# A hybrid attention and expert layer on one core: the planner's weights for ranking and score jobs raised, so that gathers are strewn differently among the work

## The chip, the cores and the metric

The kernel runs on one core of a Trainium2 chip. The metric is device time in microseconds, the median of several runs; lower is better. TensorE multiplies matrices, VectorE and ScalarE do elementwise work and reductions, POOL (GpSimd) issues the gathers and SP (SyncE) the other transfers. All of them run their own instruction streams and wait for each other by semaphores.

## The reference, cut to what matters

One layer over 1024 tokens of width 1024. Three branches (differential attention, gated linear attention "GLA", attention to a memory of 256 tokens) are projected, gated, merged and added to `x`. Then comes a product-key expert layer, and it is this part that the change concerns:

```
def _peer(xn, w_q, sub_keys, expert_u, expert_v):
    ...
    def block(xb):                                  # 128 tokens
        q = (xb @ w_q).reshape(T, H, 2, PEER_QDIM // 2)
        s = jnp.einsum('thpc,pnc->thpn', q, sub_keys).astype(jnp.float32)
        top_s, top_i = lax.top_k(s, K)              # scores: 16 of 128, for 8 heads x 2
        cand_s = top_s[:, :, 0, :, None] + top_s[:, :, 1, None, :]
        ...
        best_s, best_j = lax.top_k(cand_s.reshape(T, H, K * K), K)   # ranking
        idx = jnp.take_along_axis(cand_i.reshape(T, H, K * K), best_j, axis=-1)
        g = jax.nn.softmax(best_s, axis=-1)
        u = expert_u[idx]                           # 8 x 16 rows per token
        v = expert_v[idx]
        act = jax.nn.gelu(jnp.einsum('thkd,td->thk', u, xb).astype(jnp.float32), approximate=False)
        return jnp.einsum('thk,thkd->td', (g * act).astype(xb.dtype), v)
```

Each token picks 128 of 16384 experts, each with a row of `u` and a row of `v` (1024 floats each). All is float32.

## The kernel before

The 1024 tokens are taken in four steps of 256 (two tiles of 128). A step `n` runs, in this order on every engine: memory attention (jobs GG, GL, XQ, XQT, XS, XPT, XO), differential attention (S, WT, OV), GLA (GQK, GV, KD, AT, GO, SU), the merge (GR, OT, six gate products GATE with six branch products BR), the output product (WO), the score stage (X2T, four query products WQ, four score jobs SC, and XT of the next step) and the ranking. The ranking of a tile `t` is cut into six parts, `("R", n, t, 0..5)`, all on VectorE, and between them stand the products K, V, Q of the next step with their transposes KT and QT. At its end a tile's expert indices `idx` and weights `gw` are known (`route_done`).

The expert rows of step `n` are fetched while step `n + 1` is computed. `u` and `v` lie side by side in `peer_uv`, so a gather (`gather`, line 632) brings 128 rows of 8 KB: for 64 tokens twice, one pair `c` of gathers being two of them. A step has 256 gathers or 128 pairs. The rows land in a ring of buffers: 11 `rowbuf` tiles, parts of `kv` that are not yet or no longer needed, and for the last step W. POOL issues gathers in order, each as soon as the pair that had its buffer has been added (`rows_added`).

One pair of gathers is used up in four places:
- VectorE, `dot` (line 1608): two products with the token rows, 128x1024 each, summed.
- ScalarE, `gelu` (line 1205): one small activation, with a load of its table if another function came before.
- VectorE, `weigh` (line 1618): two diagonal tiles from activation and weight.
- TensorE, `add` (line 930): four matmuls that sum the weighted `v` rows in PSUM (`acc`); in the trace each of them shows as two. It releases the buffers.

Where the pairs stand is a planner's matter. Each job has a weight in the table `SPAN`. `spread()` takes the jobs from one step's first pick (the first part of the ranking of tile 1 in step 1, the last part of it in later steps) to the next, and gives each job a share of the 128 pairs in proportion to its weight. Every engine calls `picks.upto(job)` at the job's place and emits the pairs due by then, so the same pairs stand at the same jobs on all three engines. The 128 pairs of a step are fixed; a larger weight for some jobs takes pairs from all others. The last step's pairs (128 but one) stand alone at the end.

SP's stream loads weight blocks of 512 KB into five slots `W`, stores the normed tokens of a step (`x<-arena`, line 606), loads them back in another layout as `xr` (line 579) before it goes on with the weights of WQ, and loads the next `x`.

Of the kernel before, what the change touches and what calls it, by code (L numbers as in the profile page):

```python
# [257 lines left out]
def kv_released(n):  # L258
# [5 lines left out]


SPAN = {"GQK": 14, "QT": 1, "GG": 2, "GL": 2, "XQ": 14, "XQT": 3, "XS": 3, "XPT": 3, "XO": 3, "S": 3.3, "WT": 1, "OV": 3, "GV": 16, "KD": 3,
        "AT": 5, "GO": 2, "SU": 2, "GR": 14, "OT": 3, "GATE": 15, "BR": 8, "WO": 14, "X2T": 4, "WQ": 15, "SC": 5, "XT": 2,
        "K": 14, "V": 14, "Q": 14, "KT": 1, "R": 6}
BEFORE, SINCE = {}, {}
LAST_RANK = 1  # L270

# [1442 lines left out]
```

How the kernel before makes its waits and increments, by code:

```python
        def claim(eng, job):  # L496
            b, n = PLACE[job]
            if n:
                eng.wait_ge(bank_free[b], n)
            return bank[b], bank_full[b]
# [44 lines left out]
        @block.sync  # L545
# [7 lines left out]
            def load_blocks(last_job):  # L553
                end = max(i for i, block in enumerate(W_BLOCKS) if block[2] == last_job) + 1
                for i in range(loaded[0], end):
                    kind, col, job, (how, part) = W_BLOCKS[i]
                    if i >= W_SLOTS:
                        _, _, was, (was_how, was_part) = W_BLOCKS[i - W_SLOTS]
                        if was_part + 1 == W_PARTS[was_how]:
                            sp.wait_ge(*filled(was))
                        else:
                            sp.wait_ge(w_part_used, W_EARLY.index((was, was_part)) + 1)
                    dst = W[:, i % W_SLOTS, :]
                    sp.dma_start(dst, a["w_blocks"][W_STORED[kind, col, (how, part)]]).then_inc(w_in[i % W_SLOTS], 16)
                loaded[0] = end
# [5 lines left out]
            def load_xr(n, t):  # L572
                if n > 1:
                    sp.wait_ge(y_out, 16 * (NT * (n - 2) + t + 1))
                sp.wait_ge(x2_out[t], 16 * n)
                for j in range(2):
                    for h in range(2):
                        sp.dma_start(xr[HP * h:HP * (h + 1), t, j, :], x2_halves[NT * (n - 1) + t, j]).then_inc(xr_in[t], 16)
# [40 lines left out]
                    sp.dma_start(dist, a["dist"]).then_inc(dist_in, 16)  # L620
                load_xr(n, 1)
            sp.wait_ge(y_out, 16 * SEQ // P)
```

## Time and profile before

| | us |
|---|---|
| median of three runs | 3629.3 |
| lowest and highest | 3623.42, 3632.75 |
| span of the profiled execution | 3632.4 |

| engine | busy us (share of the span) |
|---|---|
| TensorE matmul | 2841.3 (78%) |
| VectorE | 2218.7 (61%) |
| ScalarE | 694.2 (19%) |
| POOL | 1164.0 (32%) |

The DMA queue of the gathers moved 1078.00 MB, that of SP 224.01 MB. The page cuts the span into 40 slices of 91 us; the rows further below are the stretch tables (busy time of each engine in a stage), single stretches of the timeline, and waits. The borders of the stages are the starts of their first matmuls on TensorE. A mean over the span says little here, since the stages have different limits.

### The profile page before, as it was taken

The page shows a single profiled execution, that of the slowest core. Times are in us where ns is not written, and L with a number is a line of the kernel's source. Part 1 is how long each engine was busy: PE and PEld are TensorE (multiplying, and loading weights), DVE is VectorE, ACT ScalarE, POOL GpSimd, SP SyncE. Part 2 cuts the span into 40 slices and gives each one's busy share as a digit, 9 for nine tenths or more (in the row PEclk, how much of TensorE's full clock was granted, in tenths as well). Part 3 has the DMA queues.
Part 4 walks back from the last instruction along what each step waited for, and adds up shares of the span by engine and source line. Part 5 has one row for each costly group of instructions (what it writes and reads, how often), then busy time and mean ns, then how long its engine had stood idle before and what let it go on. Part 6 is the DMA issues. An engine that isn't in the chain of part 4 may idle for free.

```text
span 3632.4 us, 31956 instructions
## 1 busy us (share of the span) xinstructions
PE 2841.3 (78%) x11208; PEld 1447.1 (40%) x11208; DVE 2218.7 (61%) x5619; ACT 694.2 (19%) x1257; POOL 1164.0 (32%) x1036
## 2 busy tenths in 40 slices
PE   8889867799987867899988767899987645555555
PEld 3567632356644313446635213455544311111111
DVE  1231276875545896875555886775554996666665
ACT  2220113621111114521111114522111000000000
POOL 0000013443332343443323243343332355444442
PEclk9999987899998988999998879899999877777777
DMA  5324559999999999999999999999999889999998
GB/s 169 105 95 151 174 200 377 377 406 424 418 425 357 388 374 372 384 421 421 418 417 371 381 368 380 364 380 425 419 425 401 370 342 400 427 427 420 427 426 338
DMA packets 212016, 1304.05 MB, mean 359 GB/s; under 512 B 25216, under 2 KB 25744, under 8 KB 80272
## 3 DMA queue, kind: packets, MB, share of 16 engines
q0 software_dynamic: 148608, 1078.00, 72.4%
q1 hardware_dynamic: 63248, 224.01, 16.8%
q8 instruction: 89, 1.46, 0.2%
q14 instruction: 71, 0.58, 0.0%
HBM read 1288.28 MB, written 13.63 MB: 358 GB/s over the span
## 4 chain that ended last, share of the span: by engine, by line
PE 47%; DMA 23%; DVE 22%; ACT 5%; issue 4%; SPq 0%; POOL 0%; POOLq 0%; DVEq 0%; ACTq 0%
PE bank L681 13%; PE acc L930 12%; PE bank L667 10%; DMA rowbuf<-in_peer_uv,idx 10%; DMA kv<-in_peer_uv,idx 7%; DVE rowbuf L1608 7%; PE bank L890 4%; DVE arena L1484 2%; DVE diag L1618 2%; DMA x<-arena 2%; DMA W<-in_w_blocks 2%; DMA W<-in_peer_uv,idx 2%; DVE arena L1481 2%; PE bank L815 1%; DVE arena L1490 1%
## 5 line engine op out<-in xcount | busy, mean ns | idle before, releaser
L632 POOL DMA_INDIRECT rowbuf<-in_peer_uv,idx x884 | 1006.1, 1138 | 2224.9 <-PE acc L930 1560.6
L930 PE MATMUL acc<-rowbuf,diag 128*64 128x512 f32 x3536 | 1066.1, 700 | 413.9 <-DVE diag L1618 403.0
L1608 DVE CUSTOM_DVE_ANT_0 rowbuf<-rowbuf,xr 128x1024 f32<-128x1024 f32 x884 | 1060.1, 1222 | 304.5 <-DMA rowbuf<-in_peer_uv,idx 303.9
L930 PEld LDWEIGHTS acc<-rowbuf,diag 128*64 128x64 f32 x3536 | 257.1, 153 | 1031.3 <-DVE diag L1618 550.4
L1205 ACT ACTIVATE acts<-dots 128x2 f32<-128x2 f32 x512 | 104.1, 203 | 2265.2 <-DVE dots L1608 2185.5
L1618 DVE TENSOR_SCALAR diag<-consts,acts,gw 128x64 f32<-128x64 f32 x1024 | 287.2, 347 | 298.6 <-ACT acts L1205 137.1
L681 PE MATMUL bank<-xnT,W 128*128 128x256 f32 x1600 | 367.9, 386 | 0.0
L667 PE MATMUL bank<-W,xnT 128*128 128x512 f32 x736 | 338.4, 610 | 0.5 <-ACT kv L985 0.5
L681 PEld LDWEIGHTS bank<-xnT,W 128*128 128x128 f32 x1600 | 301.4, 192 | 87.7 <-issue 48.7
L681 PE MATMUL bank<-arena,W 128*128 128x256 f32 x1024 | 248.7, 402 | 61.3 <-DMA W<-in_w_blocks 60.2
L930 PE MATMUL acc<-kv,diag 128*64 128x512 f32 x440 | 191.7, 747 | 75.6 <-DVE diag L1618 75.6
L681 PEld LDWEIGHTS bank<-arena,W 128*128 128x128 f32 x1024 | 202.4, 201 | 118.6 <-issue 88.2
L667 PEld LDWEIGHTS bank<-W,xnT 128*128 128x128 f32 x736 | 138.0, 194 | 193.9 <-issue 192.8
L1608 DVE CUSTOM_DVE_ANT_0 kv<-kv,xr 128x1024 f32<-128x1024 f32 x110 | 134.1, 1224 | 64.0 <-DMA kv<-in_peer_uv,idx 62.7
L632 POOL DMA_INDIRECT kv<-in_peer_uv,idx x110 | 117.8, 1071 | 143.7 <-PE acc L930 122.3
L1205 ACT ACT_TABLE_LOAD x101 | 129.6, 1283 | 10.4 <-DVE dots L1608 8.7
L667 PE MATMUL bank<-W,arena 128*128 128x512 f32 x256 | 119.5, 617 | 14.9 <-DVE arena L1462 14.9
L1481 DVE MAX8 arena<-arena 128x8 f32<-128x128 f32 (+1 forms) x384 | 76.8, 273 | 85.7 <-ACT arena L985 84.6
L890 PE MATMUL bank<-arena,W 128*128 128x256 f32 x512 | 120.1, 388 | 6.3 <-DMA W<-in_w_blocks 6.3
L890 PEld LDWEIGHTS bank<-arena,W 128*128 128x128 f32 x512 | 96.0, 192 | 40.6 <-issue 28.4
L985 ACT ACTIVATE arena<-bank 128x1024 f32<-128x1024 f32 (+7 forms) x92 | 79.5, 867 | 153.8 <-PE bank L681 91.9
L930 PEld LDWEIGHTS acc<-kv,diag 128*64 128x64 f32 x440 | 44.1, 159 | 156.2 <-DVE diag L1618 110.1
(190 smaller groups left out, 2343.2 us busy)
## 6 DMA issues: line engine op xcount, KB each, us to landing
W<-in_w_blocks SPq DMA_DIRECT2D x360, 512.0 KB
rowbuf<-in_peer_uv,idx POOLq DMA_INDIRECT x884
xs<-in_x SPq DMA_DIRECT2D x16, 512.0 KB, 10.2
xr<-x SPq DMA_DIRECT2D x32, 256.0 KB
out_y<-xs SPq DMA_DIRECT2D x8, 512.0 KB
x<-arena SPq DMA_DIRECT2D x8, 512.0 KB, 25.7
out_y<-xr POOLq DMA_DIRECT2D x8, 512.0 KB, 18.0
xs<-memory SPq DMA_DIRECT2D x3, 1024.0 KB
```

The lines of the kernel that those rows point to most:

```text
L632: pool.indirect_dma_start(rows[SLOT[g]], None, a["peer_uv"], bass.IndirectOffsetOnAxis(ap=idx[:, at // NB, at % NB:at % NB + 1], axis=0)). ...
L667: mm = pe.matmul(ps[:, t * HALF:(t + 1) * HALF], out_of[:, 2 * part + k, t * P:(t + 1) * P], w[:, k, :], start=part == 0 and k == 0, stop= ...
L681: mm = pe.matmul(ps[:, c * T:(c + 1) * T], w[:, k, :], rhs[:, k, :], start=k == 0, stop=k == KC - 1)
L815: mm = pe.matmul(ps[:, 0:P], wT[:, k * P:(k + 1) * P], kv[:, k, 1, h * DA_V:(h + 1) * DA_V], start=k == 0, stop=k == nb - 1)
L890: mm = pe.matmul(ps[:, c * T:(c + 1) * T], w[:, k, (c % 2) * P:(c % 2 + 1) * P], oT[b][:, k, :], start=k == 0, stop=k == 3)
L930: mm = pe.matmul(acc[HP * j:HP * (j + 1), h * HALF:(h + 1) * HALF], diag[:, c % DIAGS, j, :], v[:, D + h * HALF:D + (h + 1) * HALF], start ...
L985: act.activation(dst, view(job, *shape), ACT.Copy, **scale).then_inc(free_sem(job), 1)
L1205: act.activation(acts[:, c % QS, :], dots[:, c % QS, :], ACT.Gelu).then_inc(gelu_done, 1)
L1481: ins = dve.max(b[:, s], v)
L1484: ins = dve.max_index(w[:, s], b[:, s], v)
L1608: dve.tensor_tensor_reduce(out=u, in0=u, in1=xr[:, t, j, :], scale=1.0, scalar=0.0, op0=ALU.mult, op1=ALU.add, accum_out=dots[:, c % QS, j ...
L1618: ins = dve.tensor_scalar(diag[:, c % DIAGS, j, :], ident2, acts[:, c % QS, j:j + 1], gw[:, c // PAIRS % NT, at + j:at + j + 1], ALU.mult, ...
```

## The change

Two numbers of the planner's table: the weight of a score job goes from 5 to 8, that of a ranking part from 6 to 14. The computation is the same.

```diff
--- before.py
+++ after.py
@@ -264,8 +264,8 @@
-        "AT": 5, "GO": 2, "SU": 2, "GR": 14, "OT": 3, "GATE": 15, "BR": 8, "WO": 14, "X2T": 4, "WQ": 15, "SC": 5, "XT": 2,
-        "K": 14, "V": 14, "Q": 14, "KT": 1, "R": 6}
+        "AT": 5, "GO": 2, "SU": 2, "GR": 14, "OT": 3, "GATE": 15, "BR": 8, "WO": 14, "X2T": 4, "WQ": 15, "SC": 8, "XT": 2,
+        "K": 14, "V": 14, "Q": 14, "KT": 1, "R": 14}
```

Worked out from `spread()` with the two tables, the pairs that each stage emits are (before, after):

| stage | step 1 | step 2 | step 3 | step 4 |
|---|---|---|---|---|
| memory attention | | 9, 7 | 8, 7 | 9, 8 |
| differential attention | | 17, 14 | 19, 16 | 21, 17 |
| GLA | | 13, 10 | 13, 11 | 14, 12 |
| merge | | 33, 26 | 35, 30 | 38, 32 |
| output product | | 6, 5 | 6, 5 | 7, 5 |
| score stage | | 19, 18 | 21, 19 | 22, 21 |
| ranking, with K, V, Q | 7, 14 | 25, 36 | 26, 40 | 17, 32 |

On VectorE, in the ranking of tile 0 of step 4, between the first two halves of the comparison (lines 1570 and 1572), there were two pairs:

```order
L1572 TENSOR_REDUCE bf<-arena 128x64
L1618 TENSOR_SCALAR diag<-consts,acts,gw 128x64 x2
L1608 ISA rowbuf,dots<-rowbuf,xr 128x1024
L1608 ISA dots 128x1
L1608 ISA rowbuf,dots<-rowbuf,xr 128x1024
L1608 ISA dots 128x1
L1618 TENSOR_SCALAR diag<-consts,acts,gw 128x64 x2
L1608 ISA rowbuf,dots<-rowbuf,xr 128x1024
L1608 ISA dots 128x1
L1608 ISA rowbuf,dots<-rowbuf,xr 128x1024
L1608 ISA dots 128x1
L1570 TENSOR_TENSOR arena<-bf,arena 128x1024
```

In the changed kernel there are three, a third `weigh` with its two dots (the first pair's rows are left out here, they are as above):

```order
L1618 TENSOR_SCALAR diag<-consts,acts,gw 128x64 x2
L1608 ISA rowbuf,dots<-rowbuf,xr 128x1024
L1608 ISA dots 128x1
L1608 ISA rowbuf,dots<-rowbuf,xr 128x1024
L1608 ISA dots 128x1
L1618 TENSOR_SCALAR diag<-consts,acts,gw 128x64 x2
L1608 ISA rowbuf,dots<-rowbuf,xr 128x1024
L1608 ISA dots 128x1
L1608 ISA rowbuf,dots<-rowbuf,xr 128x1024
L1608 ISA dots 128x1
L1570 TENSOR_TENSOR arena<-bf,arena 128x1024
```

So two diagonals and two dots more stand between two pieces of ranking there.

On TensorE, in the merge of step 4, the last gate product (line 681) and the last branch product (line 890) held five pairs' adds (line 930; a row `x4` of line 930 is one pair):

```order
L681 MATMUL bank<-xnT,W 128x256 x8
L930 MATMUL acc<-rowbuf,diag 64x512 x4
L681 MATMUL bank<-xnT,W 128x256 x8
L930 MATMUL acc<-rowbuf,diag 64x512 x4
L681 MATMUL bank<-xnT,W 128x256 x8
L930 MATMUL acc<-rowbuf,diag 64x512 x4
L681 MATMUL bank<-xnT,W 128x256 x8
L930 MATMUL acc<-rowbuf,diag 64x512 x4
L890 MATMUL bank<-bf,W 128x256 x12
L930 MATMUL acc<-rowbuf,diag 64x512 x4
L890 MATMUL bank<-bf,W 128x256 x4
```

The same two products in the changed kernel:

```order
L681 MATMUL bank<-xnT,W 128x256 x8
L930 MATMUL acc<-rowbuf,diag 64x512 x4
L681 MATMUL bank<-xnT,W 128x256 x8
L930 MATMUL acc<-rowbuf,diag 64x512 x4
L681 MATMUL bank<-xnT,W 128x256 x16
L930 MATMUL acc<-rowbuf,diag 64x512 x4
L890 MATMUL bank<-bf,W 128x256 x4
L930 MATMUL acc<-rowbuf,diag 64x512 x4
L890 MATMUL bank<-bf,W 128x256 x12
```

One pair has left: four remain, and 16 matmuls of a product follow each other where an add stood between.

## Rows read from the trace of the kernel before

**Rows 1.** The page's 40 slices of 91 us: what DMA moved, GB/s.

```profile
GB/s 169 105 95 151 174 200 377 377 406 424 418 425 357 388 374 372 384 421 421 418 417 371 381 368 380 364 380 425 419 425 401 370 342 400 427 427 420 427 426 338
```

**Rows 2.** Stretches: us, busy us by engine, clock, DMA share, GB/s; rankings, last stretch.

```profile
core 0: us, PE busy (x) PEld busy (x) DVE busy (x) ACT busy (x) POOL busy (x), PEclk, DMA share, GB/s
531.73:576.66 44.93, 19.51 (x55) 4.76 (x53) 43.49 (x140) 5.46 (x12) 14.85 (x13) 0.65 1.01 427
...
1201.08:1357.65 156.57, 108.33 (x314) 35.64 (x313) 142.12 (x467) 22.56 (x44) 53.71 (x49) 0.84 0.92 374
...
2007.30:2177.75 170.45, 114.89 (x323) 36.57 (x321) 149.29 (x490) 23.88 (x47) 56.91 (x51) 0.81 0.91 371
...
2881.20:3003.00 121.80, 53.49 (x153) 12.62 (x152) 116.61 (x386) 10.29 (x25) 53.36 (x45) 0.72 0.82 328
3003.00:3632.40 629.40, 351.49 (x1008) 77.93 (x1008) 382.96 (x754) 25.56 (x126) 263.68 (x239) 0.77 0.99 409
```

**Rows 3.** The same table: merge and output product of steps 2, 3, 4.

```profile
806.90:1017.75 210.85, 207.96 (x890) 130.57 (x888) 114.37 (x219) 36.38 (x59) 73.53 (x68) 1.00 1.02 422
1017.75:1055.80 38.05, 38.05 (x106) 14.15 (x107) 18.93 (x37) 1.22 (x6) 13.52 (x12) 1.00 1.01 424
...
1600.90:1823.60 222.70, 215.00 (x907) 132.47 (x905) 120.88 (x233) 37.68 (x63) 80.21 (x73) 0.98 1.01 419
1823.60:1865.30 41.70, 41.70 (x114) 14.78 (x114) 18.61 (x37) 1.22 (x6) 13.09 (x12) 0.96 1.01 426
...
2447.30:2692.20 244.90, 223.47 (x932) 135.38 (x929) 133.57 (x251) 38.18 (x66) 86.86 (x78) 0.96 1.02 423
2692.20:2735.90 43.70, 43.70 (x122) 15.46 (x124) 21.71 (x43) 1.42 (x7) 14.97 (x14) 0.97 1.01 425
```

**Rows 4.** The same: memory attention, differential attention of step 3; GLA of step 4.

```profile
576.66:643.74 67.08, 52.65 (x190) 25.15 (x188) 36.06 (x72) 25.08 (x46) 20.19 (x17) 0.86 0.89 339
...
1427.70:1528.40 100.70, 77.06 (x343) 36.83 (x342) 78.50 (x187) 55.83 (x84) 43.39 (x38) 0.90 0.97 398
...
2372.90:2447.30 74.40, 71.59 (x438) 39.30 (x437) 58.10 (x115) 19.47 (x32) 34.82 (x28) 0.98 1.00 400
```

**Rows 5.** The same table: score stages of steps 2, 3 and 4.

```profile
1055.80:1201.08 145.28, 114.10 (x513) 73.13 (x513) 78.95 (x261) 24.60 (x43) 43.34 (x39) 0.87 0.97 382
...
1865.30:2007.30 142.00, 115.05 (x522) 72.82 (x522) 81.11 (x255) 23.77 (x43) 43.70 (x41) 0.89 0.97 385
...
2735.90:2881.20 145.30, 116.61 (x514) 71.71 (x514) 95.72 (x331) 18.08 (x38) 48.16 (x45) 0.91 1.00 404
```

**Rows 6.** Waits in the merge of step 4: us in total, times, longest.

```profile
DVE rowbuf L1608 <- DMA rowbuf<-in_peer_uv,idx: 83.3, 58, 3.6
```

**Rows 7.** The chain of waits in step 2's score stage: start, us, what.

```profile
1062.59 25.67 DMA x<-arena
...
1090.75 25.08 DMA W<-in_w_blocks
...
1125.94 1.87 PE acc L930 x8
```

**Rows 8.** Timeline of VectorE, two pairs on end: start, us, what, idle before.

```profile
3003.18 0.70 DVE L1618 TENSOR_SCALAR diag<-consts,acts,gw 128x64 f32<-128x64 f32 x2 [0.27 <-ACT acts L1205]
...
3006.27 0.54 DVE L1618 TENSOR_SCALAR diag<-consts,acts,gw 128x64 f32<-128x64 f32 x2 [0.27 <-ACT acts L1205]
```

**Rows 9.** Timeline of POOL: the first gather of all.

```profile
516.21 1.16 POOL L632 DMA_INDIRECT rowbuf<-in_peer_uv,idx  x1 [515.75 <-DVE gw L1595]
```

**Rows 10.** The chain in step 3's differential attention, shares by engine and line.

```profile
by line: DVE rowbuf L1608 27.3%; PE bank L815 14.9%; DVE bank L1377 9.2%; issue 8.9%; DVE diag L1618 6.9%; ACT L1118 6.4%; ACT arena L985 5.2%; ACT arena L1118 4.6%; PE acc L930 3.6%; PE bank L803 2.9%; DVE kv L1608 2.3%; DVE arena L1392 2.
```

**Rows 11.** Transfers to and from the stored tokens `x`: time to landing.

```profile
DMA to landing us min/median/max: 6.6/25.7/28.2
```

**Rows 12.** POOL's gathers in the merge and ranking of step 4: count, busy, mean ns.

```profile
L632 POOL DMA_INDIRECT rowbuf<-in_peer_uv,idx x77 | 85.8, 1115 | 151.5 <-PE acc L930 139.7 <-issue 11.9
...
L632 POOL DMA_INDIRECT rowbuf<-in_peer_uv,idx x35 | 44.0, 1256 | 61.9 <-PE acc L930 54.9 <-issue 7.0
```

## The prediction

> **What bounds the kernel now.** I read the bytes first. In the page's 40 slices the GB/s line stands between 342 and 427 from slice 7 to the last but one, with 427 as a lid that it meets again and again [rows 1]; the last 629 us, where pairs of gathers run alone, ran at 409 with the DMA engines 0.99 busy [rows 2]. A gather brings 128 rows of 8 KB, 1.049 MB, so at 427 GB/s it takes 2.46 us and a pair 4.91 us. DMA is the floor of the whole, and the question is in which stages it is not kept full.
>
> The table by stage answers that [rows 2 to 5]. One step (256 tokens) goes through seven stages, and the pairs of the step before are strewn among them. Three kinds of stage are to be seen. In the merge stage TensorE is busy 207.96 of 210.85 us in step 2, at full clock, and DMA runs at 422 GB/s; in step 4, with five pairs more, the stage lasts 244.90 us, TensorE is busy 223.47 only, DMA stays at 423, and VectorE waits 83.3 us for rows to land [rows 3, 6]. So that stage is bound by TensorE in step 2 and by DMA in step 4. In the ranking VectorE is busy 142.12 of 156.57, 149.29 of 170.45 and 116.61 of 121.80 us, and DMA drops to 374, 371 and 328 GB/s [rows 2]: VectorE is the bound there and the gathers' buffers stand full. Memory attention and differential attention are chains that pass between engines, at 339 to 398 GB/s [rows 4]. The score stage, 142 to 145 us [rows 5], holds two waits in a row: in step 2 the store of the normed tokens takes 25.67 us to land, and TensorE then waits for weight blocks until the end of a DMA piece of 25.08 us [rows 7].
>
> **What the change moves.** Of the plan's pairs, 47 go into the rankings: 7 into the first one, then 11, 14 and 15 (the table in the section on the change). They come out of memory attention (4), differential attention (10), GLA (7), merge (18), output product (4) and score stage (4). No instruction is added or removed, no wait is added, and each queue keeps the order of its own work. What moves with a pair is two dots and two diagonals on VectorE, one GELU on ScalarE, the adds on TensorE, and, because a buffer is free only when its pair has been added, the next two gathers on POOL's queue. The score jobs get a larger weight but not more pairs, since the ranking's weight outgrows it: the score stage loses one or two per step. So half of the change's title is not what the order shows; the ranking half is.
>
> **Cost in the rankings.** Two pairs on end start 3.09 us apart on VectorE (3003.18 and 3006.27), of which 0.27 us is the wait for the GELU [rows 8]. VectorE has hardly any idle time there, so each pair is on the path: 47 x 3.1 = 146 us. The lower end is 2.83 us each (the 0.27 us hidden), 133 us. The upper end is the bytes: 4.91 us each, 231 us. Which one holds is seen in step 3: 170.45 us at 371 GB/s are 63.2 MB [rows 2]; with 14 pairs more 92.6 MB, which need 217 us at 427, where VectorE's sum is 170 + 43 = 214. The two meet. In step 2 it is 58.6 + 23.1 = 81.7 MB, 191 us, against 157 + 34 = 191; in step 4 71.4 MB, 167 us, against 122 + 47 = 168; in the first ranking DMA is at 427 already, and the 15 pairs dotted by its end need 30 x 2.46 = 74 us from the first gather, which goes out at 516.21, 16 us ahead of the window [rows 9], against 16 + 45 + 22 = 83 us by VectorE. The buffers that are full when a ranking begins cover the difference, so I take VectorE's price and add 3 us for step 3: 149 us.
>
> **Savings elsewhere.** *Merge.* A pair's adds take 1.87 us of TensorE [rows 7]. Step 2 is TensorE's: 7 x 1.87 = 13 us. Step 3 lasts 222.70 us with 35 pairs; with 30, TensorE's floor, taken from step 2's 210.85 less 3 x 1.87, is 205: 17 us. Step 4: the floor for 32 pairs is 209, and its 103.6 MB (244.90 us at 423 GB/s) less 12.6 MB need 213 at 427, so 32 us. Together 62 [rows 3]. At the least the three merges give 18 x 1.87 = 34, at the most 18 x 4.91 = 88. *Output product.* 38.05 us with 6 pairs in step 2 becomes 36.2 with 5, and the 41.70 and 43.70 of the others come down to the same: 2 + 5.5 + 7.5 = 15 [rows 3]. *GLA* is TensorE's, busy 71.59 of 74.40 [rows 4]: 7 x 1.87 = 13. *Differential attention.* In the chain of step 3 the dots have 27.3 + 2.3%, the diagonals 6.9%, the adds 3.6% [rows 10], 40 us of 100.70 for 18 pairs, 2.2 us each; a part of the 6.4% of ScalarE's table loads falls with a pair as well. I take 2.5, between 1.87 and 3.1: 25 us for ten. *Memory attention* the same, four pairs: 10. *Score stage.* Four pairs x 1.87 = 7.5. Then the two waits: at the end of the merge the gathers are queued in front of the store, since DMA was the bound. With TensorE as the bound there the queue is shorter. The least landing time of such a store is 6.6 us [rows 11], so between 0 and 19 us per step can go; I take two gathers fewer ahead, 4.9 us per step, 15 in three. The last stretch, 629.40 us, keeps its pairs, and the ranking ahead of it delivers as many bytes as its pairs eat, so it starts with as many rows landed as before: 0.
>
> Sum of the savings: 62 + 15 + 13 + 25 + 10 + 7.5 + 15 = 147.5, against 149 of cost. **Forecast: no change that can be measured.** The sum is made against the profiled execution, whose span is 3632.4 us; the median of the runs shown is 3629.3, 0.1% below, and I give that, 3629.
>
> What lies under this balance: a pair moved from a TensorE-bound place (1.87) or a chain (2.5) to the ranking (3.1) loses about one microsecond; a pair moved from a DMA-bound place (4.91) wins nearly two. About 14 pairs are of the second kind, all in steps 3 and 4, the rest of the first.
>
> **A rule against the change.** POOL's time for a gather is 1115 ns on average in the merge of step 4 and 1256 in the ranking of step 4 [rows 12]: at the worst 0.14 us longer where VectorE is busiest. The Trainium skill, "SBUF — State Buffer", section "SBUF: two separate sides", says that a VectorE operation in a two-port mode shuts GpSimd out of the port through which it writes descriptors, so that gathers issued by POOL look stalled; by that, the rankings are the worst place for more of them. The row of step 4 bears it out in size only a little. As a mechanism of this kernel: 94 gathers x 0.14 = 13 us, if they lay on the path, 3642; but POOL is busy 53.36 of 121.80 us there [rows 2], so I give it 0.04, within the slower case.
>
> **The rivals.**
> *Faster, by the queue.* If the merge and output stages leave no gathers queued, the store lands in about 6.6 us and not in 25.67, 19 us in each of three steps, 57 against the 15 counted: 3587; half of that, 3608, is what I would expect of this case. For it: the DMA engines are 0.97 to 1.00 busy in the score stages [rows 5], so a landing of 25.67 us, four times the least, is time in the queue. Against it: the output product still asks for five pairs and eight weight blocks, 14.7 MB in 36 us, 408 GB/s, and the store stands behind weight blocks of its own queue too.
> *Slower, by two bounds in one place.* The merge of step 4 shows what a stage does where an engine and DMA are both near full: it lasts 10% longer than TensorE is busy [rows 3]. The rankings after the change are such a stage, 217 against 214 us in step 3. If waits for rows cost 0.5 us per pair moved there, 24 us: 3653; at the price of the bytes, 4.91, it would be 85 us, 3714. It decides once the buffers (11 to 13) are empty before the ranking ends. Against it: they begin full, and the first part of each tile's ranking has no dots between its searches, so that the gathers can catch up.
> *The change does nothing in the place named.* Excluded for the ranking by the order; for the score jobs it is so, and counted.
>
> **Chances.** No change 0.37 (3629), faster 0.34 (3608), slower 0.29 (3653, the port rule in it). A difference under 0.3%, 11 us, cannot be told from none. The range reaches from below the faster case to above the slower one: the doubtful terms are the ranking's price (0.25 us down, 0.5 up, on 47 pairs), differential attention (0.6 on ten) and the stores (15 down, 20 up), which gives 3597 to 3663; beyond lie only the full ends.
>
> **What would show it.** In the profile after, the four rankings last about 67, 191, 217 and 168 us at 410 GB/s or more, the merges 198, 205 and 213 us with TensorE busy all through, and DMA there falls under 410. The two waits of the score stage shorten by 5 us or more. The prediction is wrong if VectorE waits for landings by more than 10 us in a ranking, or if the merges do not shrink, or if the last stretch begins with empty buffers and grows.

## The result and the profile after

The changed kernel took **3655.78 us** (3652.36 to 3660.37), the kernel before in the same comparison 3629.67; the ratio is 1.0082, with a 95% interval of [1.0062, 1.0102]. It is slower by 26 us, and the interval leaves out 1. That lies inside the range and near the slower rival (3653), but the forecast was no measurable change. The profiled executions have spans of 3658.6 us after and 3632.4 before; the rest of this section is read from these two.

The bytes are the same, and the lid of 427 GB/s is still met. The table by slices of the kernel after, to be set against [rows 1]:

```profile
GB/s 168 104 94 154 173 210 409 374 366 384 396 357 391 381 409 387 310 406 423 407 394 394 410 416 383 311 388 412 414 396 406 344 421 401 427 427 421 426 427 338
```

The valleys have moved: before, DMA was low in the rankings; now it dips in differential attention and in the output product of step 2. The rankings and the last stretch in the kernel after (columns as in [rows 2]):

```profile
531.73:596.66 64.93, 30.39 (x105) 8.10 (x105) 60.32 (x173) 6.67 (x18) 30.37 (x26) 0.79 1.01 427
...
1184.20:1379.60 195.40, 130.34 (x402) 41.20 (x400) 168.92 (x488) 24.91 (x55) 81.60 (x70) 0.85 0.97 396
1976.40:2201.50 225.10, 143.34 (x443) 44.52 (x441) 193.34 (x574) 25.90 (x61) 91.46 (x80) 0.84 0.98 403
2844.00:3013.30 169.30, 85.57 (x264) 21.18 (x264) 156.49 (x470) 13.27 (x39) 84.38 (x71) 0.75 0.93 382
3013.30:3658.60 645.30, 360.41 (x1016) 79.35 (x1016) 387.23 (x761) 25.62 (x126) 262.80 (x242) 0.75 0.99 410
```

Here the last stretch begins where VectorE ends the last routing product. In [rows 2] it began at a round 3003.00; with the same border, the kernel before has 118.85 and 632.35 us:

```profile
2881.20:3000.05 118.85, 51.55 (x145) 12.13 (x144) 113.79 (x380) 10.23 (x24) 51.08 (x43) 0.71 0.82 326
3000.05:3632.40 632.35, 353.42 (x1016) 78.41 (x1016) 385.78 (x760) 25.62 (x126) 265.96 (x241) 0.77 0.99 409
```

With the same 127 pairs and the same 1016 matmuls, the last stretch is 12.9 us longer, and VectorE works no longer in it (387 against 386 us). Its waits for rows there, first after, then before:

```profile
DVE rowbuf L1608 <- DMA rowbuf<-in_peer_uv,idx: 136.5, 163, 3.7
DVE kv L1608 <- DMA kv<-in_peer_uv,idx: 53.3, 57, 4.1
```

```profile
DVE rowbuf L1608 <- DMA rowbuf<-in_peer_uv,idx: 125.6, 153, 3.6
DVE kv L1608 <- DMA kv<-in_peer_uv,idx: 51.4, 56, 2.9
```

189.8 us against 177.0: the whole of the 12.9 is waiting for rows. What DMA moved in the two stretches, first after, then before:

```profile
DMA packets 36692, 264.36 MB, mean 410 GB/s; under 512 B 4112, under 2 KB 4112, under 8 KB 4752
...
DMA packets 35927, 258.78 MB, mean 409 GB/s; under 512 B 4028, under 2 KB 4028, under 8 KB 4668
```

The rate is the same, and 5.58 MB more, 5.3 gathers, were left to move. The merge, output product and score stage of steps 2, 3 and 4 in the kernel after, against [rows 3, 5]:

```profile
807.30:1009.10 201.80, 195.31 (x835) 128.85 (x833) 93.59 (x179) 35.74 (x54) 56.75 (x54) 0.99 1.00 390
1009.10:1048.80 39.70, 39.70 (x106) 14.53 (x106) 15.08 (x31) 1.02 (x5) 9.88 (x10) 0.96 0.83 316
1048.80:1184.20 135.40, 111.52 (x498) 72.82 (x498) 86.29 (x310) 24.59 (x43) 38.67 (x35) 0.90 0.97 389
1609.80:1814.40 204.60, 201.84 (x868) 129.39 (x865) 104.93 (x203) 36.55 (x58) 63.45 (x60) 1.00 1.01 412
...
1852.40:1976.40 124.00, 109.27 (x506) 71.80 (x506) 79.31 (x261) 24.49 (x43) 41.72 (x38) 0.94 1.01 409
2450.80:2664.40 213.60, 208.85 (x882) 132.44 (x880) 110.62 (x215) 36.97 (x60) 68.46 (x65) 0.98 1.01 414
2664.40:2702.50 38.10, 38.08 (x106) 14.17 (x108) 15.77 (x31) 1.02 (x5) 12.77 (x12) 1.00 1.01 423
2702.50:2844.00 141.50, 113.42 (x506) 71.23 (x508) 92.60 (x325) 17.99 (x38) 45.24 (x42) 0.90 0.98 391
```

The merges are TensorE's now: in step 4 it is busy 208.85 of 213.60 us, and the 83.3 us for which VectorE waited there for rows [rows 6] fell to 2.9. All stages put together, in us (steps 2, 3, 4; the rankings with the first one ahead; taken from the exact starts of the matmuls, which the rows show rounded to 0.1 us):

| stage | predicted | measured, by step | sum |
|---|---|---|---|
| rankings | +149 | +20.0, +38.9, +54.6, +50.6 | +164.1 |
| merge | -62 | -9.1, -18.1, -31.2 | -58.4 |
| output product | -15 | +1.7, -3.7, -5.6 | -7.6 |
| GLA | -13 | -9.2, -5.3, -5.2 | -19.7 |
| differential attention | -25 | -3.9, -2.3, -12.4 | -18.6 |
| memory attention | -10 | -6.6, -5.4, -2.7 | -14.7 |
| score stage | -22.5 | -10.0, -18.0, -3.9 | -31.9 |
| last stretch | 0 | +12.9 | +12.9 |
| together | +1.5 | | +26.1 |

The savings are 150.9 against 147.5 predicted. What is missing stands in two rows: the rankings (15 more) and the last stretch (13 more). The border between score stage and ranking is where TensorE ends the last score product, not a place in VectorE's work: in the first run below it lies 11 us earlier in step 2, with the same 302 us for the two stages and the same time of the kernel. So the sum of these two rows is firmer than each: +132.2 against +126.5.

The rankings' excess is seen in VectorE's waits there. First the kernel before (steps 2, 3, 4), then the kernel after:

```profile
DVE diag L1618 <- ACT acts L1205: 4.3, 11, 1.6
...
DVE diag L1618 <- ACT acts L1205: 4.6, 12, 1.6
...
DVE diag L1618 <- ACT acts L1205: 1.6, 6, 0.3
```

```profile
DVE diag L1618 <- ACT acts L1205: 11.9, 23, 4.6
...
DVE diag L1618 <- ACT acts L1205: 13.0, 27, 4.6
DVE rowbuf L1608 <- DMA rowbuf<-in_peer_uv,idx: 7.5, 6, 2.2
...
DVE diag L1618 <- ACT acts L1205: 5.7, 21, 0.3
DVE rowbuf L1608 <- DMA rowbuf<-in_peer_uv,idx: 3.7, 5, 1.2
```

Waits for the GELU grew by 20 us, of which 40 x 0.27 = 11 were in the price of 3.1 already; the other 9 are two single waits of 4.6 us, one in step 2 and one in step 3. Waits for rows came to 11 us, from 1.7. With the first ranking taken in, VectorE's busy time grew by 130 us, its waits for the GELU by 22 and those for rows by 11: 163 of the 164. The longest wait for a GELU in step 2, on the timelines of ScalarE and VectorE (start, us, what, idle before):

```profile
1220.08 1.02 ACT L985 ACTIVATE kv<-bank 128x1024 f32<-128x1024 f32 x1 [6.27 <-PE bank L667]
1221.00 0.20 ACT L1205 ACTIVATE acts<-dots 128x2 f32<-128x2 f32 x1
...
1221.23 0.54 DVE L1618 TENSOR_SCALAR diag<-consts,acts,gw 128x64 f32<-128x64 f32 x2 [4.56 <-ACT acts L1205]
```

The dots were ready at about 1216.7, but the GELU stood behind a copy for which ScalarE waited on TensorE; VectorE idled 4.56 us until the diagonal. The wait of step 3 stands behind the same copy.

### The profile page after: what moved, and what is told of

Read it like the earlier page. It is cut to its first block, busy times and chain, and to the rows that moved or that the text cites. A ratio compares the mean times of both kernels' runs of the same rounds, so it can differ in the third digit from the quotient of the medians.

```text
span 3658.6 us, 31937 instructions
## 1 busy us (share of the span) xinstructions
PE 2833.4 (77%) x11208; PEld 1446.0 (40%) x11208; DVE 2210.2 (60%) x5619; ACT 689.6 (19%) x1253; POOL 1159.6 (32%) x1036
## 4 chain that ended last, share of the span: by engine, by line
PE 51%; DVE 21%; DMA 19%; ACT 4%; issue 3%; POOL 0%; SPq 0%; POOLq 0%; DVEq 0%; ACTq 0%
PE bank L681 15%; PE acc L930 13%; PE bank L667 12%; DMA rowbuf<-in_peer_uv,idx 8%; DVE rowbuf L1608 7%; DMA kv<-in_peer_uv,idx 7%; PE bank L890 5%; DVE diag L1618 2%; DVE arena L1484 2%; DMA W<-in_peer_uv,idx 2%; DVE arena L1481 1%; PE bank L815 1%; DMA W<-in_w_blocks 1%; DMA x<-arena 1%; DVE bf L1572 1%
## 5 line engine op out<-in xcount | busy, mean ns | idle before, releaser
L1459 DVE TENSOR_TENSOR arena<-bank,arena 128x1024 f32<-128x1024 f32 x24 | 29.4, 1225 | 172.5 <-PE bank L890 172.5
```

## The experiments

Before the first of them the theories were: **A**, a pair costs VectorE 3.1 us in a ranking and less where it came from, and the last stretch begins with emptier buffers; **B**, the difference comes from the score stage; **C**, only the end of the program counts.

**The score jobs' weight alone** (the ranking stays at 6).

```diff
-  "SC": 5, ... "R": 6
+  "SC": 8, ... "R": 6
```

> The kernel before with the score weight at 8 alone (ranking parts at 6). By the plan seven pairs go to the score stages (2, 1 and 2 per step more) and come out of differential attention, GLA, merge and output product, one or none per stage; the rankings keep theirs. Theory A (the cost is the ranking's pairs at 3.1 us each and a last stretch that begins with empty buffers): within 6 us of before, 3624 to 3636. Theory B (the score stage with its waits for weights is where the added pairs hurt): slower by 10 us or more.

3626.85 us (3625.01 to 3630.8) beside 3627.05 before, ratio 1.0003 [0.9993, 1.0012]. The score jobs' weight alone does nothing that can be measured, so theory B is out; the change is the ranking's weight.

**The new weights for the pairs of one step only.** `m` is 0, 1 or 2 for the pairs of step 1, 2 or 3 (which stand among the work of the step after).

```diff
+NEW_SPAN = {**SPAN, "SC": 8, "R": 14}
+NEW = (m,)
 ...
+        span = NEW_SPAN if m in NEW else SPAN
-        total = sum(SPAN[p[0]] for p in places[at:end])
+        total = sum(span[p[0]] for p in places[at:end])
```

> The changed weights for the pairs of step 1 alone (first ranking 7 to 14 pairs, ranking of step 2 25 to 35, fewer in the other stages of step 2); steps 3 and 4 as before. Theory A, from the two traces: the first ranking ends 20 us later and step 2 gives 2 more, so 3650 to 3655. Theory C (only the end of the program counts, since DMA is the floor and earlier losses are made up by a DMA that is then less far behind): within 6 us of before.

3641.88 us, ratio 1.0050 [1.0031, 1.0070]: about half of the loss. The profile has the first ranking's 19 us in full, and step 2 10.7 us shorter; the profiled execution itself took 5 us less than the median, so its stages don't show all of the 15 us. A's number was too high, C's (nothing) is out.

> The changed weights for the pairs of step 2 alone (ranking of step 3 26 to 39 pairs, merge 35 to 30 and so on); the rest as before. Theory A: step 3 of the changed kernel lasted 821.9 us against 820.1, so within 6 us of before, 3626 to 3638. Theory C: the same. If it is slower by over 12 us, the stages of step 3 depend on what step 2 leaves behind.

3629.9 us, ratio 1.0014 [1.0002, 1.0027]: the pairs of step 2 cost next to nothing on balance.

> The changed weights for the pairs of step 3 alone (ranking of step 4 17 to 32 pairs, merge 38 to 32 and so on); the rest as before. Theory A: the stages up to the last ranking win 11 us, the last stretch loses 13 since it begins with 4 rows landed and not 10: 3626 to 3638. Theory C (only the end counts): slower by 20 us or more, 3650.

3635.75 us, ratio 1.0026 [1.0014, 1.0037]. The profile shows step 4 17.1 us shorter (822.3 to 805.2) and the last stretch 12.7 us longer (645.0): what step 4 wins is mostly handed back at the end. The three parts, 15, 3 and 9 us, give the 26 us of the whole.

**Can the last stretch be had back?** The ranking of step 4 holds 34 pairs (32 in the changed kernel), but 27 of them stand in its first tile, so that gathers can catch up behind it. First with the weights of the change otherwise, then with those of before for steps 1 and 2:

```diff
+def weight(m, p):
+    if m == STEPS - 2 and p[:2] == ("R", STEPS):
+        return 22 if p[2] == 0 else 6
+    return SPAN[p[0]]
```

> The weights of the changed kernel, but in the last of the rankings those of its first tile count 22 and those of its second tile 6, so that the same 34 pairs stand there, 27 of them early and 7 late. Theory A (the last stretch grew because it begins with buffers that the dense pairs have emptied): the gathers catch up under the second tile's 7 pairs, the last stretch takes 630 to 635 us instead of 645, the ranking itself at most 3 us more, and the kernel is 10 to 14 us faster than the changed one, about 3643, still slower than before. Rival (the last stretch grew for another reason, by the clock or by the store that lies in it, or the rows that it lacks are a matter of the count of pairs and not of their places): the last stretch stays at 645 and the kernel at 3653 to 3658; or the ranking takes as much longer as the last stretch gets shorter, and the time stays too.

> The weights of the kernel before for the pairs of the first two steps; for the pairs of the third step the score jobs count 8 and the ranking's parts 22 in its first tile and 6 in its second. Theory A: the new weights for the third step alone cost 9 us in the time, with step 4 shorter by 17 and the last stretch longer by 13 in the profile; with the last stretch put back to about 632 the gain of step 4 stays, and the kernel takes 3615 to 3625, faster than both. Rival (what step 4 gains must be given back at the end, since the gathers' DMA or VectorE has a fixed sum of work behind it): 3627 to 3636, not faster than before.

3648.0 us (ratio 1.0058 [1.0045, 1.0072]) and 3642.52 us (1.0037 [1.0024, 1.0050]). Score stage, ranking and last stretch of step 4 in the first of them:

```profile
2689.90:2814.90 125.00, 110.58 (x496) 70.75 (x496) 78.55 (x256) 17.35 (x35) 42.06 (x39) 0.92 1.00 393
2814.90:3014.30 199.40, 90.61 (x281) 21.62 (x280) 175.34 (x547) 13.78 (x42) 86.31 (x78) 0.76 0.96 398
3014.30:3642.70 628.40, 356.16 (x1016) 79.23 (x1016) 385.62 (x761) 25.62 (x126) 262.66 (x241) 0.76 0.99 410
```

The last stretch went back to 628.40 as A said, but score stage and ranking together took 14 us more (the stage 16 less, the ranking 30 more), and VectorE waited in the ranking for rows:

```profile
DVE rowbuf L1614 <- DMA rowbuf<-in_peer_uv,idx: 13.9, 18, 1.2
```

What stays is the sum of the three: from the end of step 4's output product to the end of the kernel it is 952.8 us here, 959.6 in the second kernel, 956.1 in the changed one, 956.3 with the weights for step 3 alone, with 53 or 54 pairs ahead of the last stretch; with 39 pairs, in the kernel before, it is 896.5. So (956.1 - 896.5) / 14 = 4.3 us for each pair moved behind that point, near the 4.91 of the bytes, and less than that as DMA moved 397 GB/s on average from there before and 402 after. DMA is so nearly full there that the order within it wins next to nothing: one pair more and another order make 952.8 to 959.6. Both expected gains were missed by this, and the second kernel is slower even than the rival had it.

**Half of the bytes.** The gathers bring the rows of u alone and the adds read these, so that the result leaves out the rows of v. Places, instructions and waits stay. The same edit in the kernel before and in the changed one:

```diff
-  "peer_uv": np.concatenate([np.asarray(peer_u)[0], np.asarray(peer_v)[0]], axis=1),
+  "peer_uv": np.ascontiguousarray(np.asarray(peer_u)[0]),
-  pool.indirect_dma_start(rows[SLOT[g]], None, a["peer_uv"], ...
+  pool.indirect_dma_start(rows[SLOT[g]][:, 0:D], None, a["peer_uv"], ...
-  v[:, D + h * HALF:D + (h + 1) * HALF]
+  v[:, h * HALF:(h + 1) * HALF]
```

> The kernel before with gathers that bring the rows of u alone (half of the bytes); the products that add the rows read the u half, so the rows of v are left out of what is computed. Places, engines' work and waits are those of the kernel before. All theories: 3627 or less; where DMA is the bound now (part of the last stretch, the score stage) it gets shorter, by 50 to 250 us in all. It is the measure for the next run.

> The changed kernel with the same halved gathers. Theory A as far as it goes by VectorE (in the ranking a pair costs its full 3.1 us of VectorE, elsewhere less): the difference to the halved kernel before stays in the rankings, which grow by about 149 us in sum, and the whole is slower than the halved kernel before by 0 to 15 us, without the 13 us of the empty buffers at the end. Rival (the rankings and the last stretch grew because the dense pairs ask more of DMA than it gives): with half the bytes the rankings grow by less than 120 us in sum, the last stretch not at all, and the whole is faster than the halved kernel before, by 10 us or more.

3295.99 us (3294.13 to 3297.2) and 3371.28 us (3371.16 to 3372.44): the change now costs **75 us**, not 26. Neither theory had that. The halved kernel before (score stage and ranking of step 2, merge of step 4, last stretch):

```profile
1049.30:1166.70 117.40, 109.47 (x514) 71.26 (x514) 79.05 (x261) 24.48 (x43) 43.09 (x39) 0.97 0.86 301
1166.70:1323.10 156.40, 108.04 (x314) 35.35 (x312) 141.94 (x467) 22.56 (x44) 53.49 (x49) 0.84 0.60 203
...
2374.20:2598.90 224.70, 220.12 (x930) 134.10 (x928) 127.31 (x251) 38.18 (x66) 85.29 (x78) 0.99 0.83 279
...
2891.00:3292.40 401.40, 249.05 (x1016) 62.78 (x1016) 358.42 (x761) 25.62 (x126) 298.43 (x241) 0.98 0.90 319
```

and the halved changed kernel:

```profile
1048.60:1174.80 126.20, 107.51 (x498) 69.88 (x498) 86.27 (x310) 24.61 (x43) 38.93 (x35) 0.93 0.79 272
1174.80:1370.10 195.30, 130.06 (x401) 41.01 (x399) 169.00 (x488) 24.91 (x55) 81.02 (x70) 0.85 0.66 223
...
2424.80:2638.10 213.30, 208.56 (x884) 132.22 (x880) 110.51 (x215) 36.98 (x60) 69.71 (x65) 0.98 0.78 261
...
2969.00:3370.50 401.50, 250.64 (x1016) 63.26 (x1016) 358.44 (x761) 25.62 (x126) 301.67 (x243) 0.98 0.91 323
```

Three things are told apart. (1) Step 2's ranking is 156.40 and 195.30 us at 203 and 223 GB/s, within 0.2 us of what it took with all bytes; the four rankings grow by 161 us (164 with all bytes). Their price is the engines'. (2) The last stretch is 401.4 in both: its 13 us were bytes. (3) The other stages save 83 us in place of 151, so 68 us of the savings were relief for DMA: 39 in the score stages, 19 in the merges (step 4: 11.4 in place of 31.2), 10 in the rest.

**The other direction:** the ranking's weight at 3, with all bytes.

```diff
-  "R": 6
+  "R": 3
```

> The kernel before with the ranking's parts at 3 in place of 6 (score jobs 5 as before): the other direction. 23 pairs leave the rankings (4, 6, 7 and 6 or 7 fewer), most of them to the merges and to the score stages. Theory of two prices (a pair in a ranking costs 3.1 of VectorE and some 0.4 of waits for ScalarE; a pair in a merge or a score stage costs little as long as DMA has room, and its two gathers, 4.9, where DMA is full): the rankings shorten by 23 x 3.5 = 80, and the merges and score stages, whose DMA is full in the kernel before, grow by more than that, so 3635 to 3660, slower than before although the changed kernel went the other way and was slower too. Rival (one price for a pair in a ranking and a lower one everywhere else, so that the time moves in a line with the count): 26 us for 47 pairs one way gives -13 for 23 the other way, about 3615, faster than before.

3644.76 us, ratio 1.0049 [1.0033, 1.0065]: slower too. The rankings lose 23 pairs and the score stages gain 4. The first ranking shortened by 11.4 us, score stage and ranking together by 11.7, 19.7 and 17.6 in steps 2 to 4: 60 in sum, where 80 were expected of the rankings. (The rankings alone, by the end of the score products, give 51, but in step 4 a wait of 10 us that stood ahead of that border before now stands behind it.) The merges of steps 2 to 4 grew by 19.9, 21.3 and 9.5, 51 in sum, and the other stages ahead of the score stage by 32, half of it in GLA; the last stretch was 12 us shorter. From the output product of step 4 to the end it took 867 us with 33 pairs, which is (896.5 - 867) / 6 = 4.9 us for each of the 6 pairs fewer, the price by bytes once more. Step 3's merge, and VectorE's waits in it:

```profile
1610.50:1854.50 244.00, 222.80 (x931) 135.01 (x929) 132.58 (x251) 38.20 (x66) 91.15 (x78) 0.97 1.02 423
```

```profile
DVE rowbuf L1608 <- DMA rowbuf<-in_peer_uv,idx: 67.9, 47, 6.1
...
DVE kv L1608 <- DMA kv<-in_peer_uv,idx: 10.3, 6, 2.5
```

78 us of waiting for rows at 423 GB/s, from 23 in the kernel before: the merge is full of bytes. The same with half of the bytes, to see whether these are the cause:

> The kernel before with the ranking's parts at 3 in place of 6, and with gathers that bring the rows of u alone, so half of the bytes (the rows of v are left out of what is computed); to be set against the halved kernel before (3296). With all bytes the parts at 3 cost 18 us, and the merges of steps 2 to 4 grew by 20, 21 and 10 while VectorE waited there for rows that had not landed. Theory (it is DMA that makes a pair in a merge dear, VectorE and ScalarE that make one in a ranking dear): with half of the bytes the merges grow by under 8 each, the rankings shorten as with all bytes (51 in sum) or more, and the time is 3250 to 3285, faster than the halved kernel before; 75 us for 47 pairs the other way would give 37 for these 23. Rival (a merge is full by its engines too, so that pairs put there cost as much without the bytes): 3295 to 3315, not faster.

3287.55 us (3286.62 to 3289.19), 8.4 us *faster* than the halved kernel before: with the bytes halved, the sign turns. The gain was smaller than expected; the merges of steps 2 and 4 still grew by 10.1 and 7.2 us, of which TensorE's busy time is 6.4 and 6.9, and that of step 3 by nothing:

```profile
1570.50:1791.50 221.00, 218.28 (x930) 132.57 (x928) 127.32 (x251) 38.18 (x66) 84.67 (x77) 1.00 0.83 281
```

**Fewer pairs in the score stage**, where the bytes hurt most:

```diff
-  "WQ": 15
+  "WQ": 9
```

> The kernel before with the query products in the score stage at 9 in place of 15: 15 pairs fewer in the three score stages (19 to 15, 21 to 16, 22 to 16), some in each of the other stages. If the score stages are long because the gathers of their pairs hold up the weights (TensorE waited 25.5, 21.5 and 13.2 us for weights there, and with half of the bytes these stages took 117, 118 and 130 us in place of 145, 142 and 145): they shorten by 15 to 20 us each, the 15 pairs cost 2 to 3.5 each where they go, and five pairs fewer stand behind the output product of step 4, so 3600 to 3622, faster than both. Rival (the gathers in flight there come from the pairs of the merge ahead, or whatever is freed is taken at once by the pairs that are moved): score stages shorter by under 5 us each, or the merges longer by as much, and 3625 to 3645.

3637.75 us (3631.92 to 3639.08), ratio 1.0026 [1.0017, 1.0035]. The score stages did shorten, by 15.9, 22.1 and 3.7 us, but the merges grew by 6.4, 17.4 and 10.1 and the rankings by 19 in sum. In step 4 the weights still came late, with DMA at 342 GB/s in the stage; why is open:

```profile
PE bank L681 <- DMA W<-in_w_blocks: 21.9, 2, 18.2
```

This kernel also shows where the price by bytes ends: it has 34 pairs behind the output product of step 4, five fewer than the kernel before, and takes 897 us from there, as that one does with its 39. With DMA not full in the score stage, the pairs taken away won nothing.

**The first ranking left as before:** its parts count 6, all else is the change.

```diff
+def weight(m, p):
+    if p[:2] == ("R", 1):
+        return 6
+    return SPAN[p[0]]
```

> The weights of the changed kernel, but the parts of the first ranking count 6 as before, so that 6 pairs stand there in place of 14; the other 8 go to step 2 (3 to its merge, 3 to its ranking). In the changed kernel the first ranking grew by 20 us for 7 pairs, 2.9 each. Expected: the first ranking at 575 to 577 (-20), step 2 longer by 8 to 22 (3 pairs in the ranking at 3.5, the others at 0 to 2.5), so 3640 to 3655. Rival (what step 2 saved in the change came from the pairs that the first ranking took): step 2 grows by all of 20 or more and the time stays at 3655 or rises.

3661.96 us (3659.17 to 3666.91), ratio 1.0099 [1.0080, 1.0118]: the rival was right. The first ranking is back at 574.9, and step 2 takes 27.5 us more than in the changed kernel, 16.9 of them in score stage and ranking, for 3 pairs more there. Its ranking has no room left on either side, with VectorE busy 188 of 216 us and DMA at 0.98:

```profile
1169.20:1385.40 216.20, 139.53 (x425) 43.01 (x425) 187.74 (x562) 25.50 (x59) 87.41 (x76) 0.83 0.98 406
```

With all bytes none of these kernels beats the one before; ranking weights on both sides of its 6 are slower.

## Why the prediction missed

- **The bound in each kind of stage: held.** Halving the bytes shortened score stages, step 4's merge and the last stretch, and left the rankings of steps 2 and 4 as they were (156.4 and 118.7 us); that of step 3 fell by 4.
- **"The last stretch ... starts with as many rows landed as before: 0": this step failed.** It grew by 12.9 us, which the prediction had named as a sign of being wrong. The prediction's ground was that the ranking ahead "delivers as many bytes as its pairs eat". Before, the ranking moved 118.85 us x 326 GB/s = 38.7 MB, at most 36.9 gathers (a store is among the bytes, before and after), where its 17 pairs eat 34: it ended nearly three gathers richer. After, it moved 169.30 x 382 = 64.7 MB, at most 61.7, where 32 pairs eat 64: two poorer. The five gathers between are 5.2 x 2.46 = 12.8 us, and the last stretch moved 5.3 more (the 5.58 MB above). The prediction's own figures for step 4, 168 us at 427 GB/s, are 68 gathers for 64: the zero needed DMA at its lid all through the ranking, and it ran at 382. The surplus that DMA brought in that ranking before was what the last stretch lived on. With half of the bytes the last stretch doesn't grow (401.4 and 401.5). Priced from the output product of step 4 on, the 14 pairs cost 59.6 us together, not 47 less the score stage's savings.
- **The ranking's price, 3.1 us a pair, was mis-sized:** 164.1 / 47 = 3.5. VectorE's own sequence was read from two pairs in the last stretch, where ScalarE has nothing else to do. In a ranking a GELU can stand behind a copy that waits for TensorE (the 4.56 us above, once each in steps 2 and 3). The halved kernels show that bytes had little part in it (161 of 164): the waits for rows are gone there, but in step 3 the waits for another copy of ScalarE grow from 6.7 to 12.1 us in their place. Which of the engines' waits make the price is read from the traces; no run takes one away.
- **The savings: right in sum (150.9 for 147.5), not in each place,** so that the sum owes something to luck. The score stages gave 9 more, by the queue in front of store and weights, as the faster rival had it in kind: TensorE's wait for weights there fell from 21.5 us to 6.9 in step 3, hardly in step 4 (13.2 to 12.6), and from 25.5 us in step 2 to

```profile
PE bank L681 <- DMA W<-in_w_blocks: 6.7, 2, 4.3
```

  but the store, 25.67 us in [rows 7], still took 18.50, far from the least of 6.6:

```profile
1055.61 18.50 DMA x<-arena
```

  Output product and differential attention gave 7 and 6 less than counted, GLA and memory attention 7 and 5 more.
- **The slower rival** had the right time (3653) by luck and half of the mechanism. It put 24 us of waits for rows into the rankings. They stayed under 8 us in each, so the buffers did not empty inside it to any effect; they were emptier at its end, and the bill came in the last stretch.
- **The port rule.** By the Trainium skill, "SBUF — State Buffer", section "SBUF: two separate sides", GpSimd can't write its descriptors while VectorE runs an operation in a two-port mode. The trace shows no price of it here: a gather took POOL 1256 ns in the ranking of step 4 before [rows 12], and with nearly twice the pairs there it takes less:

```profile
L632 POOL DMA_INDIRECT rowbuf<-in_peer_uv,idx x64 | 75.6, 1181 | 83.1 <-PE acc L930 71.2 <-issue 11.6 <-DVE xr L1640 0.3
```

  So that rule explains no part of the 26 us, and a chance of 0.04 was enough for it.
- **The chances.** The slower case had 0.29 and was the one that came. Two terms were set at their favourable value, VectorE's price from a quiet stretch and the zero at the end, with no upper bound for the zero; the 328 GB/s of that ranking in [rows 2], more than its 17 pairs eat, would have given one.

## What to carry to other kernels

Where work is strewn to fill two resources, price a move by both at the place it goes to and at the place it leaves, and then ask what idle time of the second resource was a reserve for the stage behind: before the change DMA, with room to spare, brought more in the last ranking than was eaten there, and this fed the last stretch. A last stretch that one resource bounds reaches back as far as that resource is nearly full, here to the output product of the last step, and each unit of work moved behind that point costs nearly its whole price there (4.3 to 4.9 us of 4.91), in whatever order it stands. Run the change once with the second resource taken away: a net of 26 us came apart into 75 us of engine time and some 50 of relief for DMA.

## What was not expected of the hardware

With half of the bytes per gather the last stretch ran at 319 GB/s and VectorE became its bound (busy 358 of 401 us), so that it fell from 632 us to 401 and not to half. TensorE's granted clock in it, a mean over its two levels of 1.2 and 2.4 GHz, rose from 0.77 of full speed to 0.98, while its 1016 matmuls and their order stayed the same and it was busy 249 us of 401 in place of 353 of 632. Its waits for a pair's diagonals there were 2.1 us each on average with all bytes (264.9 us in 124) and 1.2 with half of them (140.3 in 122): the clock was lower where TensorE stood idle for longer between pairs.
